# A two-layer encoder with routed experts: 24 ring slots, expert weights loaded by whole matrices, norm vectors on the weights' queue, pooling by token tile

### What does this kernel compute?

```python
def pool_mixer(x, w_pool, scale):
    ...
    pooled = window_sum / count - xg
    y = jnp.einsum('bsgc,gcd->bsgd', pooled, w_pool).reshape(B, S, D)
    return (y * scale).astype(x.dtype)

def grouped_moe(x, w_router, router_bias, w_gate, w_up, w_down):
    ...
    for e in range(N_EXPERTS):
        h = jax.nn.silu(xt @ w_gate[e]) * (xt @ w_up[e])
        y = y + gates[:, e:e + 1] * (h @ w_down[e])

def reference(x, ...):
    for layer in range(DEPTH):
        ...
        x = layer_norm(ALPHA * x + mix, ln_g[layer, 0], ln_b[layer, 0])
        ffn = grouped_moe(x, w_router, router_bias, w_gate[layer], w_up[layer], w_down[layer])
        x = layer_norm(ALPHA * x + ffn, ln_g[layer, 1], ln_b[layer, 1])
    return x
```

### What was edited?

- The ring has 24 slots. Room comes from buffers that now lie in ring slots: the scaled queries and keys of the first mixer, its tables, and all norm vectors; the arena shrinks.
- An expert matrix is one load of four units, its rows laid out eight to a partition; the first matrices of layer 0 are cut in twos and then in ones, the last matrix of layer 1 in ones.
- With that layout the two column halves of the gate and up matrices, and of the gathered tokens, are taken as runs of four with gaps of four; the down matrix stays in plain halves.
- Norm vectors 1, 2 and 3 and the pooling's scale are issued by the sync engine on the weights' queue: 1 and 2 and the scale ahead of layer 1's weights, 3 behind them. Slots 0 to 3 are held between the layers by windows, pooling weights and two pairs of norm vectors.
- The scatter of an expert is issued behind the first unit of the next expert's gate matrix, except for the last.
- The pooled products loop over token tiles outside and groups inside, and the first tile waits for its own tokens alone.
- The gates are no longer copied per round.

```diff
-RING, UNIT = 20, 2048
-PAIR = 2
+RING, UNIT = 24, 2048
 W_IN_UNITS, W_OUT_UNITS = 12, 4
 MIX_UNITS = W_IN_UNITS + W_OUT_UNITS
-EXPERT_UNITS = 12
+MATRIX_UNITS = 4
+EXPERT_UNITS = 3 * MATRIX_UNITS
 TURN_UNITS = NE * EXPERT_UNITS
 
 
 
-MIX_SLOT = (0, 1, 4, 5, 8, 10, 14, 16) + (0, 1, 4, 5) + (8, 10, 14, 16)
-SLOT_EARLY, SLOT_QK, SLOT_GLA, SLOT_BIAS, SLOT_PROB, SLOT_SOFT = 2, 6, 7, 9, 12, 13
-HIGH_SLOT, LOW_SLOT = (17, 11, 15), 18
-
-
-POOL_SLOT = tuple((TURN_UNITS + i) % RING for i in range(2))
-POOL_UNITS = len(POOL_SLOT)
-FIRST_SLOT = (0, (TURN_UNITS + POOL_UNITS) % RING)
+MIX_SLOT = (4, 5, 6, 7, 12, 13, 18, 20) + (4, 5, 6, 7) + (12, 13, 18, 20)
+SLOT_SCALED, SLOT_EARLY, SLOT_QK, SLOT_GLA, SLOT_BIAS, SLOT_UNUSED, SLOT_PROB, SLOT_SOFT = 0, 2, 8, 9, 10, 11, 14, 15
+HIGH_SLOT, LOW_SLOT = (22, 16, 17), 21
+SLOT_TABLES, SLOT_NORM0 = 19, 23
+
+
+
+POOL_UNITS = 2
+SLOT_WINDOWS, SLOT_W_POOL, SLOT_NORM1, SLOT_NORM2 = 0, 1, 2, 3
+BETWEEN_LOADS = (1, 1, 0, 0)
+SLOT_NORM3 = 4
+NORM_SLOT = (SLOT_NORM0, SLOT_NORM1, SLOT_NORM2, SLOT_NORM3)
+FIRST_SLOT = (0, MATRIX_UNITS)
...
+def pieces_of(layer):
+
+    for matrix in range(TURN_UNITS // MATRIX_UNITS):
+        units = MATRIX_UNITS
+        if layer == 0 and matrix < RING // MATRIX_UNITS:
+            units = 2
+        elif layer == 0 and matrix < RING // MATRIX_UNITS + 2 or layer == 1 and matrix == TURN_UNITS // MATRIX_UNITS - 1:
+            units = 1
+        for first in range(0, MATRIX_UNITS, units):
+            yield MATRIX_UNITS * matrix + first, units
+
+
+PIECES = [dict(pieces_of(layer)) for layer in range(2)]
...
+        norm_par = [ring[:, slot, :].rearrange("p (b n) -> p b n", b=2) for slot in NORM_SLOT]
...
-        gla_tmp = ln_par[:, :, :, :].rearrange("p a b n -> p (a b n)")
+        gla_tmp = ring[:, SLOT_SCALED:SLOT_SCALED + 2, :].rearrange("p s n -> p (s n)")
...
-        silu_g, hidden = xT_flat[:, 0:512], xT_flat[:, 512:1024]
-        hT = xT_flat[:, 1024:1536].rearrange("p (j n) -> p j n", j=4)
-        y_sb = xT_flat[:, 1536:2048]
-
-        pool_m = ring[:, POOL_SLOT[0], 0:NT * 4 * (P + POOL_REACH)].rearrange("p (s g t) -> p s g t", s=NT, g=4)
+        silu_g = hidden = xT_flat[:, 0:512]
+        hT = xT_flat[:, 512:1024].rearrange("p (j n) -> p j n", j=4)
+        y_sb = xT_flat[:, 1024:1536]
+        scatT = xT_flat[:, 1536:1792].rearrange("p (t n) -> p t n", t=NT)
+        scat = xT_flat[:, 1792:2048].rearrange("p (t n) -> p t n", t=NT)
+
+        pool_m = ring[:, SLOT_WINDOWS, 0:NT * 4 * (P + POOL_REACH)].rearrange("p (s g t) -> p s g t", s=NT, g=4)
+        scale_at = NT * 4 * (P + POOL_REACH)
+        scales = ((0, 3, ring[:, SLOT_WINDOWS, scale_at:scale_at + 3 * POOL_W]), (3, 4, arena[:, 1312:1312 + POOL_W]))
+        w_pool = ring[:, SLOT_W_POOL, :].rearrange("p (g k n) -> p g k n", g=4, k=2)
...
-                for j in range(0, TURN_UNITS, PAIR):
-                    e, part = divmod(j, EXPERT_UNITS)
-                    m, q = divmod(part, 4)
+                for j, units in PIECES[layer].items():
+                    matrix, q = divmod(j, MATRIX_UNITS)
+                    e, m = divmod(matrix, 3)
                     slot = moe_slot(layer, j)
                     if j >= RING:
-                        sp.wait_ge(unit_used, turn * TURN_UNITS + moe_used(layer, j + 1 - RING))
+                        sp.wait_ge(unit_used, turn * TURN_UNITS + moe_used(layer, j + units - 1 - RING))
                     elif first:
-                        first(slot)
+                        first(slot, units)
                     else:
-                        sp.wait_ge(unit_used, last_turn * TURN_UNITS + moe_used(layer, last_of_slot(layer, slot + 1)))
-                    src = weights[layer][m][(4 * e + q) // PAIR]
-                    dst = ring[:, slot:slot + 2, :].rearrange("p s (k n) -> p (s k) n", k=2)
-                    if alone(layer, j + 1):
-                        for i in range(PAIR):
-                            rows = slice(2 * i, 2 * i + 2)
-                            sp.dma_start(dst[:, rows, :], src[:, rows, :]).then_inc(landed[slot + i], 16)
-                    else:
-                        sp.dma_start(dst, src).then_inc(landed[slot], 16)
+                        sp.wait_ge(unit_used, last_turn * TURN_UNITS + moe_used(layer, last_of_slot(layer, slot + units - 1)))
+                    sp.dma_start(ring[:, slot:slot + units, :].rearrange("p s (k n) -> p (s k) n", k=2),
+                                 weights[layer][m][e][:, 2 * q:2 * (q + units), :]).then_inc(landed[slot], 16)
...
+                elif slot == SLOT_TABLES:
+                    sp.wait_ge(oT_psum, 4)
+                elif slot == SLOT_NORM0:
+                    sp.wait_ge(x_ready, NT)
...
+            def after_layer_0(slot, units):
+                if slot < MATRIX_UNITS:
+                    sp.wait_ge(x_ready, 3 * NT)
                 else:
-                    sp.wait_ge(unit_used, more0 * TURN_UNITS + moe_used(0, last_of_slot(0, slot)))
-
-            pool_units = ((pool_m, A["pool_windows"].rearrange("(s p) g t -> p s g t", p=P)),
-                          (ring[:, POOL_SLOT[1], :].rearrange("p (g k n) -> p g k n", g=4, k=2),
-                           A["w_pool"][0].rearrange("g (k p) n -> p g k n", p=P)))
-            for slot, (dst, src) in zip(POOL_SLOT, pool_units):
-                sp.wait_ge(unit_used, more0 * TURN_UNITS + moe_used(0, last_of_slot(0, slot)))
-                sp.dma_start(dst, src).then_inc(landed[slot], 16)
-            load_turn(1, turns0, None, lambda slot: after_layer_0(slot + 1))
+                    sp.wait_ge(unit_used, more0 * TURN_UNITS + moe_used(0, last_of_slot(0, slot + units - 1)))
+
+            sp.wait_ge(unit_used, more0 * TURN_UNITS + moe_used(0, last_of_slot(0, MATRIX_UNITS - 1)))
+            def load_norm(i):
+                layer, which = divmod(i, 2)
+                for n, a in enumerate(("ln_g", "ln_b")):
+                    sp.dma_start(norm_par[i][:, n, :], A[a][layer, which].partition_broadcast(P)).then_inc(norm_in[i], 16)
+
+            load_norm(1)
+            sp.dma_start(pool_m, A["pool_windows"].rearrange("(s p) g t -> p s g t", p=P)).then_inc(landed[SLOT_WINDOWS], 16)
+            sp.dma_start(w_pool, A["w_pool"][0].rearrange("g (k p) n -> p g k n", p=P)).then_inc(landed[SLOT_W_POOL], 16)
+            for first, stop, dst in scales:
+                sp.dma_start(dst, A["pool_scale"][0, POOL_W * first:POOL_W * stop].partition_broadcast(P)).then_inc(scale_in, 16)
+            load_norm(2)
+            load_turn(1, turns0, None, after_layer_0)
...
+            sp.wait_ge(unit_used, (turns0 + more1) * TURN_UNITS + moe_used(1, last_of_slot(1, SLOT_NORM3)))
+            load_norm(3)
...
-            def load_ln(i):
-                layer, which = divmod(i, 2)
-                for n, a in enumerate(("ln_g", "ln_b")):
-                    pool.dma_start(ln_par[:, i % 2, n, :], A[a][layer, which].partition_broadcast(P)).then_inc(ln_in[i], 16)
-
             pool.wait_ge(gla_o_psum, NT)
-            load_ln(0)
-            load_ln(1)
-            pool.wait_ge(oT_psum, 4)
-            pool.dma_start(pool_scale_sb, A["pool_scale"][0].partition_broadcast(P)).then_inc(pool_in, 16)
-            for i in (2, 3):
-                pool.wait_ge(x_ready, NT * (i - 1))
-                load_ln(i)
+            for n, a in enumerate(("ln_g", "ln_b")):
+                pool.dma_start(norm_par[0][:, n, :], A[a][0, 0].partition_broadcast(P)).then_inc(norm_in[0], 16)
...
+            def fours(src, h):
+
+                return src.rearrange("p (n h k) -> p h n k", h=2, k=4)[:, h, :, :]
+
             def gather(m):
                 pe.wait_ge(pick_ready, m + 1)
                 for t in range(NT):
                     for h in range(2):
                         last = mm(bank[7][SLOTS * h:SLOTS * (h + 1), :], pick[:, t, :],
-                                  x_sb[:, t, HALF * h:HALF * (h + 1)], start=t == 0, stop=t == NT - 1)
+                                  fours(x_sb[:, t, :], h), start=t == 0, stop=t == NT - 1)
...
-            def stream(dst, lhs, layer, unit0, turns0, layer_turn):
+            def stream(dst, lhs, layer, unit0, turns0, layer_turn, between=None, columns=True):
 
                 for q in range(4):
                     slot = moe_slot(layer, unit0 + q)
-                    if q % PAIR == 0:
-                        pe.wait_ge(landed[slot], moe_landed(layer, unit0 + q, turns0, layer_turn))
-                    elif alone(layer, unit0 + q):
+                    if unit0 + q in PIECES[layer]:
                         pe.wait_ge(landed[slot], moe_landed(layer, unit0 + q, turns0, layer_turn))
                     for kk in range(2):
                         k = 2 * q + kk
+                        weight = ring[:, slot, D * kk:D * (kk + 1)]
                         for h in range(2):
                             last = mm(dst[SLOTS * h:SLOTS * (h + 1), :], lhs[:, k % 4, SLOTS * (k // 4):SLOTS * (k // 4 + 1)],
```

(153 more changed lines are left out.)

4 lines of the change are left out of this document (removed).

### Where does the old version spend its time?

The page is one execution under the profiler, slowest core; times in us unless marked ns, Lnnn a source line. Parts: engine busy times, 40 slices in busy tenths (PEclk is TensorE's granted clock), DMA queues, the critical chain, the costliest instruction groups (busy, mean ns, idle before and its releaser), DMA issues.

```text
span 1118.0 us, 12362 instructions
## 1 busy us (share of the span) xinstructions
PE 1025.6 (92%) x5102; PEld 447.9 (40%) x5102; DVE 259.1 (23%) x566; ACT 149.3 (13%) x271; POOL 10.3 (1%) x24
## 2 busy tenths in 40 slices
PE   6999868999999999999999569999999999999995
PEld 5998653333333333333333433333333333333331
DVE  4666752111111111111111641111111111111114
ACT  6535520000000000000001121000000000000001
POOL 1000000000000000000000000000000000000000
PEclk9999887999999999999999859999999999999998
DMA  9735693999999999999999989999999999999993
GB/s 360 290 114 226 237 410 151 430 428 428 426 427 429 427 427 429 426 428 427 427 428 417 427 340 375 429 428 426 427 427 428 428 428 426 429 428 426 428 429 142
DMA packets 35049, 432.18 MB, mean 387 GB/s; under 512 B 3911, under 2 KB 5207, under 8 KB 8236
## 3 DMA queue, kind: packets, MB, share of 16 engines
q1 hardware_dynamic: 33276, 425.39, 90.4%
q0 software_dynamic: 1712, 5.92, 1.3%
HBM read 430.24 MB, written 1.06 MB: 386 GB/s over the span
## 4 chain that ended last, share of the span: by engine, by line
PE 82%; DMA 8%; DVE 7%; issue 1%; ACT 1%; DVEq 0%; SPq 0%
PE bank L862 55%; DMA ring<-w_up_dram 8%; PE bank L565 5%; PE bank L841 5%; PE bank L894 5%; PE bank L583 3%; PE bank L584 2%; PE bank L585 2%; DVE xT L1521 2%; DVE small L1401 1%; DVE x_sb L1407 1%; DVE x_sb L1415 1%; PE bank L952 1%; DMA ring<-x_T_dram 0%; PE bank L723 0%
## 5 line engine op out<-in xcount | busy, mean ns | idle before, releaser
L862 PE MATMUL bank<-ring,arena 128*64 128x512 f32 x2048 | 453.7, 600 | 5.7 <-DMA ring<-w_up_dram 3.7
L862 PEld LDWEIGHTS bank<-ring,arena 128*64 128x64 f32 x2048 | 145.5, 138 | 309.2 <-issue 303.0
L862 PE MATMUL bank<-ring,xT 128*64 128x512 f32 x1024 | 226.8, 595 | 0.0
L1515 DVE TENSOR_TENSOR xT<-xT,bank 128x512 f32<-128x512 f32 x32 | 22.0, 689 | 490.3 <-PE bank L862 490.3
L862 PEld LDWEIGHTS bank<-ring,xT 128*64 128x64 f32 x1024 | 70.6, 137 | 133.3 <-issue 128.6
L894 PE MATMUL bank<-xT,arena 64*128 64x512 f32 x256 | 63.6, 615 | 28.7 <-DVE xT L1521 28.7
L1164 ACT ACTIVATE xT<-bank 128x512 f32<-128x512 f32 x32 | 19.1, 597 | 494.0 <-PE bank L862 494.0
L981 ACT ACTIVATE arena<-bank 128x512 f32<-128x512 f32 (+3 forms) x71 | 34.0, 479 | 317.6 <-PE bank L841 274.8
L1521 DVE COPY xT<-bank 128x512 f32<-128x512 f32 x32 | 22.1, 692 | 213.0 <-PE bank L862 213.0
L841 PE MATMUL bank<-x_sb,arena 128*64 128x512 f32 x272 | 67.7, 620 | 0.0
L894 PEld LDWEIGHTS bank<-xT,arena 64*128 64x128 f32 x256 | 22.1, 186 | 72.0 <-DVE xT L1521 56.9
(11 more groups left out here) (191 smaller groups left out, 599.9 us busy)
## 6 DMA issues: line engine op xcount, KB each, us to landing
ring<-w_gate_dram SPq DMA_DIRECT2D x64, 2048.0 KB, 26.4
ring<-w_up_dram SPq DMA_DIRECT2D x64, 2048.0 KB, 25.8
ring<-w_down_dram SPq DMA_DIRECT2D x63, 2048.0 KB, 24.3
ring<-w_in_units_dram SPq DMA_DIRECT2D x12, 1024.0 KB, 13.9
ring<-w_out_units_dram SPq DMA_DIRECT2D x4, 1024.0 KB, 4.7
ln_par<-ln_g_dram POOLq DMA_DIRECT2D x4, 512.0 KB, 7.7
ln_par<-ln_b_dram POOLq DMA_DIRECT2D x4, 512.0 KB, 8.7
ring<-w_down_dram SPq DMA_DIRECT2D x2, 1024.0 KB, 41.2
```

What stands on the lines that cost most here:

```text
L862: last = mm(dst[SLOTS * h:SLOTS * (h + 1), :], lhs[:, k % 4, SLOTS * (k // 4):SLOTS * (k // 4 + 1)], ring[:, slot, D * kk + HALF * h:D * k ...
L1515: v.tensor_tensor(hidden, silu_g, bank[5][:, :], ALU.mult).then_inc(h_ready, 1)
```

### How long did it take before?

| | |
|---|---|
| median of 3 runs | 1118.95 us (1116.32 to 1119.1) |
| profiled execution, its own time | 1119.85 us |
| span of the profile | 1118.0 us |
| TensorE busy | 1025.6 us, 92% |
| VectorE busy | 259.1 us, 23% |
| ScalarE busy | 149.3 us, 13% |
| moved by DMA | 432.18 MB, mean 387 GB/s |

### What was expected?

The prediction took DMA to bound the end of each layer, with TensorE close behind. Gains of 8 and 8 us less losses of 3.6 and 3.5 us made 9 us, and the forecast was 1110 us, range 1102 to 1117.

### Did it help?

The kernel now needs 1.1% less time.

| | before | changed |
|---|---|---|
| median | 1117.63 us (4 runs) | 1105.14 us (4 runs, 1102.5 to 1106.97) |
| ratio | | 0.9887, 95% interval 0.9856 to 0.9918 |
| span of the profile | 1118.0 us | 1100.3 us |
| TensorE busy | 1025.6 us | 1018.2 us |
| first expert's stream begins | 178.4 us | 175.4 us |

The kernel is 12.5 us faster by the medians. The two profiles are 17.7 us apart, because the changed kernel's is of its fastest run and the kernel before's of a slower one than its median. Near the end of the first mixer the granted clock was 0.50 in both; in the changed kernel's profile it was back at 1.00 from 174 us on, in the other not before 184, and the experts began 3.0 us sooner. So the profiles serve for where time goes, and the medians for how much.

A forecast was written before the change was run, and what follows sets the result against it.

The forecast's parts named there:

- The end of each layer hangs on DMA: Experts of both layers: DMA needs 29.4 us per expert, TensorE 27.17, so DMA's standstills of 17 and 8 us count.
- Issuing the scatter later only spends the lead sooner; little of it reaches the end: Experts: a later scatter saves TensorE about 0.9 us times 32, but only uses up the full ring's lead sooner.
- What the forecast put down to DMA alone, 9 us: Whole kernel: the net gain from DMA's terms, 8 + 8 - 3.6 - 3.5, 9 us.
- pooling by token tile: Pooling: looping by tile saves TensorE some 2 us, of which little reaches the end.
- Four more slots fill the first standstill, net 8 us, and the second vanishes, 8 us: DMA idle with the ring full: four slots take 9.8 us into the first stop, net 8; the second stop goes, 8.
- The pause of 4 us that larger pieces were to bring near 200 us: Layer 0's first expert: unit 32 waits for all of expert 0; eight single units before it finish about 4 us earlier.
- The rate was taken as fixed at 428 GB/s: Expert weight streams: DMA moves an expert's 12.58 MB at 428 GB/s, in 29.4 us.
- A whole up matrix must land first, 3.5 us: Last up matrix: all of it must land before its first row is used, not two units; 3.5 us lost.
- The strongest way to slower, reads in runs of four with gaps of four: Gate and up streams a quarter slower, each expert 3.5 us less 0.9 longer, about 1200 us; slower overall had 0.08.
- the norm vectors on the weights' queue: Norm vectors 1, 2 and scale, 2.6 MB, enter DMA's busy stretch, vector pair 3 leaves it: 3.6 us lost.

### Why the prediction came out right, and the step of it that failed

The kernel was forecast at 1110 us, range 1102 to 1117, and measured 1105.1, ratio 0.9887 (0.9856 to 0.9918). The side and the range were right; the account behind them was wrong in one step, and it had two gains of DMA too small. That the number came near is in part luck: without the late scatter, to which the forecast gave next to nothing, the kernel took 1113.0 us.

**The main cause: two limits lay 2.2 us apart per expert, and the change moved both.** In the kernel before TensorE took 27.2 us per expert, 0.9 us of it a wait for VectorE's copy ahead of the scatter. DMA, at 428 GB/s for 12.58 MB, took 29.4 us, and a ring filled ahead of each layer covered the difference. The deeper ring and its loads cut DMA's idle time, the late scatter TensorE's expert, and most of the gain, 7.9 us of 12.5, needs both. The parts were tried apart:

| kernel | ratio to before (95% interval) | TensorE waits for the copy | for weights |
|---|---|---|---|
| before | 1 | 28.7 us | 3.7 us |
| late scatter alone | 1.0001 (0.9986 to 1.0016) | 1.8 us | 27.0 us |
| all but the late scatter | 0.9955 (0.9934 to 0.9975) | 29.1 us | none |
| all, but loads only 20 units ahead | 1.0043 (1.0028 to 1.0058) | 2.1 us | 26.5 us |
| whole change | 0.9887 (0.9856 to 0.9918) | 2.1 us | 20.1 us |

The late scatter alone gives nothing, the rest without it gives 0.45%, and both together 1.1%.

**"The end of each layer hangs on DMA": right for the kernel before.** With the late scatter alone TensorE's shorter experts turned into waits for weights (27.0 us, where it was 3.7), the last up matrix of layer 0 was ready at the same moment within 0.1 us, and the time stayed (ratio 1.0001).

**"Issuing the scatter later only spends the lead sooner; little of it reaches the end": this step failed.** It holds for the kernel before, and not beside the other parts. The forecast took all of DMA's gain for the end without asking where TensorE would then stand. With the scatter put back in the changed kernel, the time is 1113.0 us and TensorE waits for no weights at all: at 27.2 us per expert it sets the end itself. Of the 27.0 us that the late scatter takes from its waits for the copy (29.1 less 2.1), 7.9 reach the end (1113.0 less 1105.1). What the forecast put down to DMA alone, 9 us, gave 4.2 at most (1117.3, the kernel before beside that run, less 1113.0), for then TensorE is the limit; and these 4.2 hold whatever the pooling by token tile gave, too.

**"Four more slots fill the first standstill, net 8 us, and the second vanishes, 8 us": right in kind; the second had its size, the first was too small.** Between the layers DMA is busy 0.99 of a stretch where it was idle for 8.2 us of 12. Ahead of the first expert it stands still for 12.0 us and not 17.4. What it gained there is read from what it moved in the first 200 us: 259 GB/s before and 280 with the change, 4.2 MB or 9.8 us of its work. In the profiles with the scatter put back and with loads in pairs, whose experts began no sooner than before, it was 271 and 269 GB/s, 5.6 and 4.7 us. The forecast had 8 us there and took off some 6 us of the same stretch, for the 2.6 MB of norm vectors and scale that are loaded later, which leaves 2. The pause of 4 us that larger pieces were to bring near 200 us is smaller: 390 GB/s for 16 us where 431 is the rule, 1.5 us. With loads held to 20 units ahead, all else as changed, the kernel takes 1122.0 us, 16.9 more than with 24, and DMA stands for 23 us ahead of the first expert; some of the 16.9 can be TensorE's lower clock in that kernel.

**The rate was taken as fixed at 428 GB/s; it rose to 431.** No term of the forecast had that. Loads of 4 MiB, with 32 KB in one piece per partition, move 431 GB/s in both stages, and with pairs of 2 MiB and all else kept it is 428 again. Over some 900 us of streaming 0.7% is 6 us of DMA time (an estimate); pairs also save the wait for a whole matrix, and the time of the kernel with pairs, 1107.9 us, is 2.7 over the changed one, with intervals that overlap. That size changes the rate is shown; what it is worth is not.
The Trainium skill, "DMA: Bandwidth & Descriptors", section "Where 436 GB/s comes from", gives 435 GB/s as the ceiling of the 16 ports into SBUF. The trace agrees in that no long stretch goes over it: 431 in the changed kernel.

**"A whole up matrix must land first, 3.5 us": as forecast.** Its stream behind the last arrival is 7.09 us, where it was 3.65.

**The strongest way to slower, reads in runs of four with gaps of four, did not come.** Between 200 and 580 us, where both kernels had the full clock, matmuls that read gate and up weights so have a mean of 594 ns in the changed kernel, and 594 ns before, without gaps (first line before, second changed):

```profile
L862 PE MATMUL bank<-ring,arena 128*64 128x512 f32 x896 | 195.6, 594 | 0.0
...
L873 PE MATMUL bank<-ring,arena 128*64 128x512 f32 x911 | 202.1, 594 | 7.4 <-DMA ring<-w_gate_dram 6.4 <-DMA ring<-w_up_dram 1.0
```

The Trainium skill, "SBUF — State Buffer", section "Door 1: The DMA port swizzle (why `[64,N]` ≈ `[32,N]`)", says that reads within one line of 16 bytes, four floats, run at full bandwidth. By that rule runs of four cost nothing, and the trace agrees.

**Not tried apart:** the norm vectors on the weights' queue (3.6 us in the forecast), pooling by token tile, and the gates that are no longer copied. From the last down matrix of layer 0 to the first stream of layer 1 it was 50.5 us, 48.0 with the change and 48.5 with the change but the scatter put back; the forecast gave the pooling some 2 us, little of it at the end. What the gain of single terms adds up to in the median is not shown either, for the two profiles lie 5 us further apart than the medians.

What is left after the change is DMA: with an eighth of the bytes of whole-matrix loads left out and TensorE's work kept, the time is 1082.2 us, and TensorE waits for no weights.

### What carries over to other kernels?

Where a buffered stream ends a stage with a few short waits, the producer and the consumer are both near the limit: put down the time of each per step, take each gain against the other's limit, and add no gain that the other side caps. Parts that give nothing alone can be worth most of a change together, so a part tried alone is no verdict on it. A deeper ring pays at the stage's start, in the time that the transfers would stand still with it full. With the ring held to 20 units ahead the rest of the change cost 4.8 us (1122.0, where the kernel before took 1117.3); that its larger loads, which wait for four free units and not two, are the reason is likely and not shown. A busy share of 1.00 doesn't say that DMA is the limit: it stayed 1.00 with an eighth of the bytes left out, at 418 GB/s, while TensorE waited for no weights.

### What did the runs show of the hardware?

The rate of long weight streams depends a little on the size of a load: 430 to 431 GB/s with loads of 4 MiB in pieces of 32 KB per partition, 427 to 428 with 2 MiB and 16 KB, on one queue with the engines busy throughout. Size of load and size of piece weren't told apart.

Waits of two microseconds in a stream that is otherwise busy can be followed by a lower clock. With loads held to 20 units ahead TensorE waited 1.9 us for a gate matrix up to 1072 us, and the granted clock of the window behind was 0.67, part of it at the lower level of 1.2 GHz (a line has start:end, length, busy time and instructions of TensorE, its weight loads, VectorE, ScalarE and GpSimd, then granted clock, DMA's busy share, GB/s):

```profile
1068.00:1072.00 4.00, 2.32 (x12) 0.57 (x8) 1.52 (x5) 0.00 (x0) 0.00 (x0) 1.00 1.00 426
1072.00:1076.00 4.00, 3.73 (x12) 1.20 (x14) 0.00 (x0) 0.00 (x0) 0.00 (x0) 0.67 0.95 410
```

It does not always follow. In the changed kernel TensorE waited 2.4 us for a gate matrix up to 516.6 us, and the eight matmuls behind it took 1.94 us at full clock; behind a wait of 2.0 us up to 1025.9 us eight such matmuls took 2.74 us. In the kernel held to 20 ahead they took 3.63 us at 527 us, behind a wait of 2.0 us:

```profile
516.58 1.94 PE L873 MATMUL bank<-ring,arena 128*64 128x512 f32 x8 [2.41 <-DMA ring<-w_gate_dram]
...
1025.94 2.74 PE L873 MATMUL bank<-ring,arena 128*64 128x512 f32 x8 [1.98 <-DMA ring<-w_gate_dram]
...
527.17 3.63 PE L876 MATMUL bank<-ring,arena 128*64 128x512 f32 x8 [2.04 <-DMA ring<-w_gate_dram]
```
